# Gathering the experts' rows in fp32 from one array, in place of three bf16 parts

**Profiler page.** The page is one execution under the profiler, slowest core; times in us unless marked ns, Lnnn a source line. Parts: engine busy times, 40 slices in busy tenths (PEclk is TensorE's granted clock), DMA queues, the critical chain, the costliest instruction groups (busy, mean ns, idle before and its releaser), DMA issues.

```text
span 1164.5 us, 16859 instructions
## 1 busy us (share of the span) xinstructions
PE 1126.0 (97%) x6852; PEld 490.1 (42%) x6852; DVE 444.4 (38%) x955; ACT 136.3 (12%) x296; POOL 103.2 (9%) x142
## 2 busy tenths in 40 slices
PE   8999999999999999999999999999999999999996
PEld 6547788544333333333333333333333333333332
DVE  6776758462232222333332223222222222222224
ACT  3113241141000000000000000000000000000002
POOL 6377730000000000000000000000000000000000
PEclk9999999999999999999999999999999999999998
DMA  9973379989999999999999999999999999999995
GB/s 374 389 287 109 109 287 390 419 321 423 426 428 425 429 429 431 431 430 430 431 430 432 430 432 431 429 427 432 431 431 430 432 432 431 431 431 422 428 424 214
DMA packets 41227, 459.40 MB, mean 395 GB/s; under 512 B 3716, under 2 KB 4232, under 8 KB 17896
## 3 DMA queue, kind: packets, MB, share of 16 engines
q1 hardware_dynamic: 40480, 458.09, 93.9%
q10 hardware_dynamic: 712, 0.81, 0.2%
HBM read 457.83 MB, written 1.05 MB: 394 GB/s over the span
## 4 chain that ended last, share of the span: by engine, by line
PE 77%; DMA 17%; DVE 3%; ACT 1%; issue 1%; SPq 1%; DVEq 0%
PE ps L1061 30%; PE ps L1108 16%; DMA ring<-in_w_gu 16%; PE ps L638 6%; PE ps L1029 4%; PE ps L973 3%; PE ps L635 3%; PE ps L822 2%; PE ps L1085 2%; PE ps L840 2%; PE ps L805 1%; PE ps L897 1%; DMA ring<-in_first 1%; PE ps L1093 1%; ACT tmp L1313 1%
## 5 line engine op out<-in xcount | busy, mean ns | idle before, releaser
L1061 PE MATMUL ps<-ring,zone 128*64 128x512 f32 x1024 | 227.0, 595 | 10.3 <-DMA ring<-in_w_gu 10.3
L1108 PE MATMUL ps<-ring,tmp 128*64 128x512 f32 x1016 | 225.1, 594 | 10.4 <-ACT tmp L1313 10.4
L1061 PE MATMUL ps<-zone 128*64 128x512 f32 x1024 | 227.2, 595 | 0.5 <-DMA zone<-in_w_gu 0.4
L1801 DVE TENSOR_TENSOR x_tok<-x_tok,ps 128x512 f32<-128x512 f32 x128 | 81.9, 682 | 260.6 <-PE ps L1029 259.3
L1061 PEld LDWEIGHTS ps<-ring,zone 128*64 128x64 f32 x1024 | 70.6, 137 | 162.5 <-issue 143.4
L1108 PEld LDWEIGHTS ps<-ring,tmp 128*64 128x64 f32 x1016 | 83.5, 137 | 131.3 <-issue 130.7
L1061 PEld LDWEIGHTS ps<-zone 128*64 128x64 f32 x1024 | 70.5, 137 | 153.5 <-issue 146.2
L1310 ACT ACTIVATE hT<-hT 128x256 f32<-128x256 f32 x64 | 24.0, 417 | 722.7 <-DVE hT L1816 722.7
L1816 DVE TENSOR_SCALAR hT<-ps 128x256 f32<-128x256 f32 x64 | 24.2, 420 | 190.7 <-PE ps L1061 190.7
L1795 DVE TENSOR_TENSOR tmp<-ps,zone 128x512 f32<-128x512 f32 x32 | 22.1, 692 | 162.5 <-PE ps L1108 162.5
L638 PE MATMUL ps<-hT,ring 128*128 128x256 f32 x320 | 73.9, 388 | 3.0 <-DVE hT L1468 1.9
(11 more groups left out here) (328 smaller groups left out, 839.3 us busy)
## 6 DMA issues: line engine op xcount, KB each, us to landing
ring<-in_w_down SPq DMA_DIRECT2D x60, 2048.0 KB, 18.5
zone<-in_w_gu SPq DMA_DIRECT2D x23, 4096.0 KB, 27.6
ring<-in_w_gu SPq DMA_DIRECT2D x23, 4096.0 KB, 29.9
zone<-in_w_gu SPq DMA_DIRECT2D x14, 2048.0 KB, 13.4
ring<-in_w_gu SPq DMA_DIRECT2D x13, 2048.0 KB, 14.4
ring<-in_w_in SPq DMA_DIRECT2D x16, 1024.0 KB, 14.6
ring<-in_w_ada SPq DMA_DIRECT2D x16, 1024.0 KB, 12.4
ring<-in_w_gu SPq DMA_DIRECT2D x10, 1024.0 KB, 9.0
```

The source lines that it names most:

```text
L1061: last = mm(ps[CAP * h:CAP * h + CAP, b, :], hg[:, 2 * j + kk, :], w[:, kk, D * b + 512 * h:D * b + 512 * h + 512], start=False, stop=(j = ...
L1108: last = mm(ps[CAP * h:CAP * h + CAP, 3, :], actT[:, q, j, :], row[:, 512 * h:512 * h + 512], start=False, stop=(j == DN_PIECES - 1 and q ...
L1801: V.tensor_tensor(x_tok[:, t, 512 * h:512 * h + 512], x_tok[:, t, 512 * h:512 * h + 512], ps[:, bank + h, :], ALU.add).then_inc(S["comb_ad ...
```

**Starting point.**

- median of 3 runs: 1164.39 us (1163.98 to 1164.95)
- profiled execution: its time, its span: 1166.29 us, 1164.5 us
- busy: TensorE, VectorE, ScalarE: 1126.0, 444.4, 136.3 us
- granted TensorE clock, of full speed: 0.996
- DMA moved: 459.40 MB, mean 395 GB/s
- DMA rate, 800 to 1000 us: 430 GB/s
- the matmuls by w_gu (L1061): TensorE idle for DMA before them: 10.3 us (ring slots), 0.4 us (zone slots)
- gather, L973: 48.8 us for 1488 bf16 matmuls of 128x128 by 128x64

**Reference program.**

```python
h2 = modulate(rms_norm(x, g_ffn), sh2, sc2)
logits = (h2 @ w_router + b_router).astype(float32)
top_vals, top_idx = lax.top_k(logits, 4)
top_w = jax.nn.softmax(top_vals, axis=-1)
# for every expert e, for the tokens routed to it:
gu = xb @ w_gu[e] + b_gu[e]                      # w_gu[e] is 1024 x 2048
gate = jnp.minimum(gu[:, :1024], 7.0)
up = jnp.clip(gu[:, 1024:], -7.0, 7.0)
act = (up + 1.0) * gate * jax.nn.sigmoid(1.702 * gate)
y = (act @ w_down[e] + b_down[e]) * weight       # w_down[e] is 1024 x 1024
x = x + gt2 * sum_of(y)
return rms_norm(x, g_final)
```

**Patch.** The three bf16 parts go. ScalarE writes the normalized tokens in fp32 to `xn_tok`, and every gather multiplies them by an fp32 `pick`: 16 fp32 matmuls an item in place of 48 bf16 ones, and 8 in place of 24 in the first half of item 0's gather. Small rows move to other places (`pickwT`, `weight_rows`, `gfin_row`; the activation is written over `up`), and VectorE reads the positions from PSUM itself. The room of the parts, with the mixer's gate row, holds a whole down piece (2 MB) of expert 6, loaded ahead: three quarters after `merged`, one after the third `x1`. No piece of expert 4 is loaded ahead any more.

```diff
@@ -228,22 +228,20 @@
     merged_at = phases_at[:, 2 * wide:3 * wide]
-    xpart = zone[:, 16384:19456].bitcast(BF16).rearrange("p (c i d) -> p c i d", c=3, i=TT)
+    early_rows = zone[:, 16384:20480].rearrange("p (q n) -> p q n", q=4)
     hg = gates[:, 1536:2048].rearrange("p (f s) -> p f s", f=KD)
...
     late = hT.rearrange("p k t -> p (k t)")
-    gate, up, sig, act_ = (late[:, 512 * j:512 * j + 512] for j in range(4))
+    gate, up, sig = (late[:, 512 * j:512 * j + 512] for j in range(3))
+    pickwT, weight_rows = late[:, 6 * T:7 * T], ptmp[:, T:2 * T]
     squares = tmp.rearrange("p r n -> p (r n)")
...
     ysb = tmp[:, 1, :]
-    pick = ptmp[:, 0:TT * CAP // 2].bitcast(BF16).rearrange("p (i s) -> p i s", i=TT)
+    pick = ptmp[:, 0:2 * P].rearrange("p (i s) -> p i s", i=TT)[:, :, 0:CAP]
     hotb = ptmp[:, CAP:2 * CAP]
-    pick32 = ptmp[:, 2 * CAP:3 * CAP]
     wr2 = ptmp[:, 256:512].rearrange("p (k e) -> p k e", k=KD)
-    gfin_row = [a[32 * h:32 * h + 1, :] for h in range(2) for a in (xn_tok[:, 1, 3 * T:4 * T], condb[:, :, :].rearrange("p k n -> p (k n)"))]
-    early_rows = [gate_mix, xn_tok[:, 0, :]]
-    poswt, pickwT = xn_tok[:, 1, 0:2 * T], xn_tok[:, 1, 2 * T:3 * T]
+    gfin_row = [a[32 * h:32 * h + 1, :] for h in range(2) for a in (late[:, 7 * T:8 * T], condb[:, :, :].rearrange("p k n -> p (k n)"))]
     brow = cst[:, C_BIAS:C_BIAS + D]
@@ -371,7 +369,7 @@
     WARM = (12, 5, 5, 2)
-    EARLY = 4
+    EARLY = 6
@@ -473,14 +471,13 @@
             half_gu(1, 0, 0), half_gu(1, 0, 1), half_gu(1, 1, 1)
+            sp.dma_start(early_rows[:, 0:3], dn_rows(EARLY)[:, 1, 0:3]).then_inc(early_dn_in, 16)
             for j in range(4):
...
             sp.wait_ge(S["x1"], 3)
-            sp.wait_ge(S["x_split"], 1)
-            for b in range(2):
-                sp.dma_start(early_rows[b], dn_rows(EARLY)[:, 1, 2 + b]).then_inc(early_dn_in, 16)
+            sp.dma_start(early_rows[:, 3], dn_rows(EARLY)[:, 1, 3]).then_inc(early_dn_in, 16)
@@ -499,13 +496,12 @@
                 next_fine_gu(e + 1, (e + 1) % 2)
-                if e == EARLY:
-                    next_dn(e, e, (0,))
-                    sp.wait_ge(w_used, e * PASS + (USED - PASS + GU_PIECES + DN_PIECES))
-                    dn_two(e, 1, 0, dn_in[1])
-                else:
-                    next_dn(e, e)
-            with sp.Fori(FINE // 2 + 1, AHEAD) as q:
+                next_dn(e, e)
+            next_gu(EARLY, EARLY, 0)
+            next_dn(FINE, FINE)
+            next_gu(EARLY + 1, EARLY + 1, 1)
+            next_dn(EARLY, EARLY, (0,))
+            with sp.Fori(EARLY // 2 + 1, AHEAD) as q:
                 next_gu(2 * q, 2 * q, 0)
@@ -929,11 +925,10 @@
             pe.wait_ge(S["pick_half"], 1)
-            pe.wait_ge(S["x_split"], 1)
+            pe.wait_ge(S["xh_set"], 1)
             for f in range(KD):
-                for c in range(3):
-                    mm(ps[:, 2 + f // 4, CAP * (f % 4):CAP * (f % 4) + CAP], xpart[:, c, 0, stored(f)], pick[:, 0, :],
-                       start=(f % 4 == 0 and c == 0), stop=False, skip_group_check=True)
+                mm(ps[:, 2 + f // 4, CAP * (f % 4):CAP * (f % 4) + CAP], xn_tok[:, 0, stored(f)], pick[:, 0, :],
+                   start=(f % 4 == 0), stop=False, skip_group_check=True)
             pe.wait_ge(S["h2_sb"], 2)
@@ -952,7 +947,7 @@
             for f in range(KD):
-                last = mm(ps[:, 2 + f // 4, CAP * (f % 4):CAP * (f % 4) + CAP], xn_tok[:, 1, stored(f)], pick32,
+                last = mm(ps[:, 2 + f // 4, CAP * (f % 4):CAP * (f % 4) + CAP], xn_tok[:, 1, stored(f)], pick[:, 1, :],
                           start=False, stop=True, skip_group_check=True)
@@ -969,9 +964,8 @@
                     for i in range(TT):
-                        for c in range(3):
-                            last = mm(ps[:, 2, CAP * f:CAP * f + CAP], xpart[:, c, i, stored(f)], pick[:, i, :],
-                                      start=(i == 0 and c == 0), stop=(i == TT - 1 and c == 2), skip_group_check=True)
+                        last = mm(ps[:, 2, CAP * f:CAP * f + CAP], xn_tok[:, i, stored(f)], pick[:, i, :],
+                                  start=(i == 0), stop=(i == TT - 1), skip_group_check=True)
                 last.then_inc(S["hg_up"], 1)
@@ -1011,7 +1005,7 @@
                 else:
-                    pe.wait_ge(S["pw_sb"], i)
+                    pe.wait_ge(S["pwT_set"], i)
                 for h in range(2):
@@ -1072,8 +1066,6 @@
                     pe.wait_ge(S["pick_set"], i + 2)
-                    if first:
-                        pe.wait_ge(S["x_split"], TT)
                     gather()
@@ -1090,32 +1082,35 @@
                         pe.wait_ge(S["act_set"], i * 2 + (j // 2 + 1))
-                    last = nc.tensor.transpose(ps[:, j // 2, P * (j % 2):P * (j % 2) + P], act_[:, P * j:P * j + P], ident)
+                    last = nc.tensor.transpose(ps[:, j // 2, P * (j % 2):P * (j % 2) + P], up[:, P * j:P * j + P], ident)
                     if j % 2 == 1:
...
                 for j in range(DN_PIECES):
-                    pe.wait_ge(dn_in[j], i * 16 + 32)
-                    w = dn_slot(j)
+                    early = j == DN_PIECES - 1 and not fewer and not first and i == EARLY
+                    if early:
+                        pe.wait_ge(early_dn_in, 32)
+                    else:
+                        pe.wait_ge(dn_in[j], i * 16 + (16 if j == DN_PIECES - 1 and fewer else 32))
+                    w = early_rows if early else dn_slot(j)
                     for q in range(4):
...
                             pe.wait_ge(last_dn_in, 16)
-                        if early and j == DN_PIECES - 1 and q == 2:
-                            pe.wait_ge(early_dn_in, 32)
-                        row = early_rows[q - 2] if early and j == DN_PIECES - 1 and q >= 2 else w[:, q]
                         if j == 0 and q % 2 == 0:
...
                         for h in range(2):
-                            last = mm(ps[CAP * h:CAP * h + CAP, 3, :], actT[:, q, j, :], row[:, 512 * h:512 * h + 512],
+                            last = mm(ps[CAP * h:CAP * h + CAP, 3, :], actT[:, q, j, :], w[:, q, 512 * h:512 * h + 512],
                                       start=False, stop=(j == DN_PIECES - 1 and q == 3), skip_group_check=True)
...
-            item(0, 0, 1, first=True, odd=32)
+            item(0, 0, 1, first=True, odd=32, fewer=False)
             gate_row(1)
...
             for q in range(FINE // 2):
-                item(2 * q + 1, 1, q + 1, odd=q * 16 + 32)
-                item(2 * q + 2, 0, q + 2, odd=q * 16 + 48, early=(2 * q + 2 == EARLY))
-            with pe.Fori(FINE // 2, COARSE // 2) as q:
+                item(2 * q + 1, 1, q + 1, odd=q * 16 + 32, fewer=False)
+                item(2 * q + 2, 0, q + 2, odd=q * 16 + 48, fewer=False)
+            item(FINE, 1, EARLY // 2, fewer=False)
+            item(EARLY, 0, EARLY // 2 + 1, fewer=False)
+            with pe.Fori(EARLY // 2, COARSE // 2) as q:
                 item(2 * q + 1, 1, q + 1)
@@ -1272,9 +1267,7 @@
             act.wait_ge(S["rstd_set"], 1)
-            nc.scalar.activation(halves(xpart[:, 0, 0]), odd_last(x_tok[:, 0, :]), ACT.Copy, scale=stat[:, 2, 0:1]).then_inc(S["xh_set"], 1)
-            act.wait_ge(S["xr_set"], 1)
-            nc.scalar.copy(xpart[:, 1, 0], xn_tok[:, 0, :]).then_inc(S["xm_set"], 1)
+            nc.scalar.activation(halves(xn_tok[:, 0, :]), odd_last(x_tok[:, 0, :]), ACT.Copy, scale=stat[:, 2, 0:1]).then_inc(S["xh_set"], 1)
@@ -1290,16 +1283,12 @@
             nc.scalar.activation(halves(xn_tok[:, 1, :]), odd_last(x_tok[:, 1, :]), ACT.Copy, scale=stat[:, 2, 1:2]).then_inc(S["sq2"], 1)
-            act.wait_ge(S["sq2"], 3)
-            nc.scalar.copy(xpart[:, 0, 1], xn_tok[:, 1, :]).then_inc(S["xh_set"], 1)
             for i in range(TT):
...
                 nc.scalar.activation(rt[:, 3, i, :], lg[:, i, :], ACT.Exp, bias=rs[:, i, 0:1]).then_inc(S["ex_set"], 1)
-            act.wait_ge(S["xr_set"], 2)
-            nc.scalar.copy(xpart[:, 1, 1], xn_tok[:, 1, :]).then_inc(S["xm_set"], 1)
             act.wait_ge(S["rT_up"], 1)
             nc.scalar.copy(brow[3 * EXPERTS:P, 0:2 * T], ps[3 * EXPERTS:P, 3, :]).then_inc(S["rT_sb"], 1)
-            act.wait_ge(S["x_split"], TT)
+            act.wait_ge(S["logit_up"], 4)
             for r in range(4):
@@ -1313,11 +1302,9 @@
                 act.wait_ge(S["pw_up"], i + 1)
-                if first:
-                    act.wait_ge(S["x_split"], TT)
-                else:
+                if not first:
                     act.wait_ge(S["pwT_set"], i)
-                nc.scalar.copy(poswt, ps[:, 5, :]).then_inc(S["pw_sb"], 1)
+                nc.scalar.copy(weight_rows, ps[:, 5, T:2 * T]).then_inc(S["pw_sb"], 1)
@@ -1702,13 +1689,8 @@
             add_rows_of(1, 0, 512, ps[:, 6, :])
-            dve.wait_ge(S["xh_set"], 1)
```

(20 more changed lines are left out.)

**Effect.** Change in run time: +4.9%.

| | before | after |
|---|---|---|
| median | 1164.44 us (1163.98 to 1164.95, 4 runs) | 1222.66 us (1221.74 to 1224.10, 4 runs) |
| ratio, 95% interval | | 1.0492 (1.0474 to 1.0510) |
| profiled execution: its time, its span | 1166.29, 1164.5 us | 1222.35, 1220.5 us |
| granted TensorE clock | 0.996 | 0.999 |

The change costs 58.2 us. The forecast was +50, and the measured time lies 3.7 us above the end of its range. The profiled execution of the kernel before was itself 1.9 us over the median; the two spans differ by 56.0 us.

A forecast was written before the change was run, and what follows sets the result against it. The prediction took TensorE to bound the kernel throughout: 62.1 us for 30 gathers and about 1.5 for item 0's, less 10.7 of weight waits and 2.9 at the start, net +50.0; likeliest 1213 us, range 1206 to 1219.

The forecast's parts named there:

- That the fp32 gather can be priced by the half of item 0's gather that was fp32 before: In the gathers: 32 fp32 records take about 3.6 us, at the old first pass's one every 0.113 us.
- the way to a faster kernel that the forecast named against itself: In the gathers: 32 fp32 records cost no more than 48 bf16, weight loads hidden; 1159 us; chance of faster 0.03.
- The gather adds 2.07 us an item: In each item on TensorE: about 3.6 us for 1.51, nothing hiding it; period 29.77 us; 30 gathers add 62.1 us.
- The making of the parts would save 3.9 us on the chain, 2.9 net: Ahead of the first pass: splitting from 241.41 to 245.74 goes except 0.4 us, saving 3.9, less 1.0 for fp32 matmuls.
- The 1.0 us more for fp32 in that half: In the first half of item 0's gather: eight fp32 matmuls in place of 24 bf16 ones cost 1.0 us.
- The gather made during item 0 adds only 1.5 us: In item 0: its longer gather adds about 1.5 us, because TensorE waits there for VectorE anyway.
- The waits for weights go, 10.7 us: In the last third of the gathers: TensorE's waits for weights, 10.3 + 0.4 us, vanish.
- DMA's pace no longer matters and the early load brings nothing: Across the items: period 29.77 us exceeds DMA's 29.26, so TensorE bounds throughout and weights loaded early bring nothing.

**Why the direction was right and the size too small.**

**The main cause, shown.** TensorE bounds the expert items, and the gather is serial work on it. As 16 fp32 matmuls it takes 3.72 us an item, as 48 bf16 ones 1.51. Thirty items grow by 2.21 us each, 66.3 us in all, less the 10.7 us of waits for weights that go. With the fp32 gather as the only change the old kernel took 1220.92 us; with the bf16 gather put back as the only change the new one took 1162.74, where the kernel before had 1164.80. The rest of the change is worth about -2 us while the gather is bf16, and nothing or a little more time (+1.7 us) once it is fp32.

**That the fp32 gather can be priced by the half of item 0's gather that was fp32 before: right.** That half had 16 records of 128x64 in 1.97 us, each 0.275 long, one every 0.113 us. The new gather has 32 in 3.79 us, the last one 0.276 long: again 0.113. So 32 fp32 records do cost more than 48 bf16 ones, and the way to a faster kernel that the forecast named against itself was not open.

**The gather adds 2.07 us an item: the term that was mis-sized most, +4.2 us.** The old gather was read as a slot, from its first record to the next step's (1.51 us, of which 48 spacings of 0.029 are 1.41). The new one was worked out as spacings alone, 32 of 0.113 us: 3.62, and 2.11 more than 1.51, which was put down as 2.07. The last record's handover to the next step, about 0.1 us, was missing on one side. Like for like it is 3.72 against 1.51. Thirty items at 2.21 are 66.3 us, where 62.1 was forecast: about 3 us of the difference is the handover, about 1 the rounding.

**The making of the parts would save 3.9 us on the chain, 2.9 net: wrong, by 3.6 us.** The chain ran there through VectorE and ScalarE, and the forecast took its length as the gain. But TensorE had its own work alongside, the last products by w_out, which ended just before the parts were ready: it was idle 0.19 us in all. Without the parts, the first half of item 0's gather follows those products at once: it starts 1.72 us behind the start of their last group (242.53 to 244.25) in place of 2.07 (243.80 to 245.87), which saves 0.35 us and not 3.9. The 1.0 us more for fp32 in that half was right (1.83 us in place of 0.79). From the last group to item 0 TensorE needs 11.77 us in place of 11.08: 0.7 lost where 2.9 was to be won. The same 11.1 us stand in the run of the old kernel with only the fp32 gather (241.27 to 252.34), and the same 11.8 in the run of the new one with only the bf16 gather put back (241.48 to 253.24).

**The gather made during item 0 adds only 1.5 us, as TensorE waits there for VectorE anyway: wrong, it added 2.15.** From the start of item 0 to that of item 1 it is 29.63 us before and 31.78 after. The wait for VectorE that was to absorb almost 0.6 was 0.21 in all.

**The waits for weights go, 10.7 us: right, and 1.15 us more went than that.** From the start of item 1 to that of item 31 it is 897.4 us, 30 equal periods, in place of 841.8, before and then after:

```profile
284.51 1.08 PE L1061 MATMUL ps<-zone 128*64 128x512 f32 x4
...
1126.32 3.65 PE L1061 MATMUL ps<-zone 128*64 128x512 f32 x16
```

```profile
286.08 2.37 PE L1055 MATMUL ps<-zone 128*64 128x512 f32 x10
...
1183.47 7.09 PE L1055 MATMUL ps<-zone 128*64 128x512 f32 x32
```

The difference is 55.6 us, so 66.3 - 55.6 = 10.7 us went there (the profile names 10.1 of it as waits for DMA). The last item, to the end of the kernel, is 1.15 us shorter, of which 0.6 are waits of the same kind; the forecast's 10.7 held those already.

**DMA's pace no longer matters and the early load brings nothing: right.** With nothing loaded ahead the kernel took 1221.23 us against 1222.66, no wait for weights appears in either, and both take 966.2 us from item 0 to the end.

The four differences come to 4.2 + 3.6 + 0.65 - 1.15 = 7.3 of the 8.2 us between +50.0 and +58.2. The last microsecond is within what executions of one program differ by (1163.1 to 1167.8 us in 13 of the kernel before). In the two profiles the same terms make 57.3 us and the spans differ by 56.0: the changed kernel was 1.3 us ahead when it reached its last group of products by w_out (242.53 in place of 243.80). The change need not be the cause of that, as the old kernel with only the fp32 gather, whose code is the same up to there, reached it at 241.27. The range was drawn for the spacing of the records and for the waits; the spacing was the best-known number in the sum, and the saving at the start had no room of its own. That the direction came out right is not luck: the term that carries it, 30 times the longer gather, was read from the right rows.

The Trainium skill ("TensorE: Matmul & The Clock Gate", sections "LDWEIGHTS (loading the stationary operand)" and "Weight-path perf modes — Fast Weight Load (FWL) and DoubleRow") says that a weight load costs its columns divided by 1.2 in ns, an estimate of 106.7 at 128, and that the fast load is not for fp32. The trace agrees on the first within 7 ns for fp32: 0.113 us a record, the same with 64 and with 32 moving columns. By the second only the bf16 gather has the fast load; its records came every 0.029 us, the fp32 ones 3.9 times as far apart, and no run here shows the fast load by itself.

**What to carry to other kernels.**

With a new 128x128 weight load for every 64 moving columns, count records and multiply by the spacing seen for that type, not by columns or by matmuls: for fp32 the spacing was the same with 32 and with 64 moving columns, and the weight loads filled 113.1 of the gather's 117.3 us (45.1 of 48.8 in bf16, where the columns were not varied). Here 48 bf16 records were cheaper than 32 fp32 ones by 2.2 us. Before you book a chain through other engines as a gain, look at what the bounding engine does over the same stretch: here the chain was 3.9 us long, the engine was idle 0.19 us of it, and 0.35 us was gained. And compare slot with slot, from the first record to the next step's first record, on both sides of a difference that is taken thirty times.

**What was not expected of the hardware.**

In the changed kernel with 32 moving columns for each fp32 weight load in place of 64, TensorE stayed busy by the records and did less work, yet the granted clock fell behind every gather. In one item the gather ran at 1.00, from about 1 us behind it a stretch at 0.54, then 0.73, then 1.00 again. In the next item it was 0.80 just behind the gather, then 0.50 for 6.2 us, which is the lower of the two levels, 1.2 of 2.4 GHz (the columns: length, busy PE, PEld, DVE, ACT, POOL, granted clock, DMA share, GB/s):

```profile
657.79:658.80 1.01, 1.01 (x9) 0.21 (x8) 0.86 (x2) 0.00 (x0) 0.00 (x0) 0.80 0.75 324
658.80:660.40 1.60, 1.48 (x8) 0.74 (x5) 0.52 (x1) 0.45 (x2) 0.00 (x0) 0.50 1.04 451
660.40:665.00 4.60, 4.59 (x12) 1.62 (x14) 1.00 (x4) 0.57 (x2) 0.00 (x0) 0.50 0.83 356
```

The down matmuls behind the 31 gathers took 8.2 to 9.5 us each in place of 7.09; in the last item, which makes no gather, they took 7.09 as with all columns. The kernel took 1283.23 us, 60.6 more than with all columns. With 64 columns the stretches behind the gather had 1.00 throughout:

```profile
870.58:874.30 3.72, 3.72 (x35) 3.65 (x33) 3.20 (x8) 0.27 (x1) 0.00 (x0) 1.00 1.02 440
874.30:875.30 1.00, 1.00 (x9) 0.20 (x8) 0.86 (x2) 0.00 (x0) 0.00 (x0) 1.00 0.76 328
875.30:876.30 1.00, 0.67 (x8) 0.44 (x5) 0.72 (x2) 0.51 (x2) 0.00 (x0) 1.00 1.06 459
876.30:880.50 4.20, 4.19 (x20) 1.76 (x22) 0.81 (x3) 0.41 (x2) 0.00 (x0) 1.00 1.07 460
```

It is one run, and why the clock fell stays open; that the halved gather brings it on is argued from its place, and from the last item, which has no gather and no fall (and hardly any DMA traffic either, 5 GB/s). The Trainium skill (the same page, section "What's actually happening") says that the clock gate sets its ratio by how busy the array has been; the fall behind the gather does not contradict that, and no run here measures it apart.
